# Norm sums, row additions and the normalising of v moved between engines and places in an eight-core streaming encoder

## The edit

It makes seven edits. (1) In layer 0 the norm sums of ("mix", 2) and ("ffn", 0) go from GpSimd to TensorE (`direct`), with the eight matmuls of each put between rows of the output projection. (2) In layer 2 the norm sum and the Ln/Exp of ("mix", 4) go from tile 1 to tile 2. (3) In the first MLP unit of even layers VectorE adds one row of the last tile and writes one row of the ("ffn", 1) norm in turn, where it did four additions, eight norm rows, four additions. (4) In odd layers GpSimd sums ("ffn", 0) before it waits for a weight load instead of after it. (5) The pooling weights have a semaphore of their own, so that the pooling matmuls no longer wait for the bias table. (6) The normalising of the v rows goes from VectorE to ScalarE, after copy 1 of Z (after copy 3 in tile 0 of layer 2), as scale times v plus bias; (7) for it VectorE computes one small bias, minus mean times rstd.

```diff
--- before.py
+++ after.py
@@ -385,6 +385,7 @@
     GM = cnt("gmask_landed", 16)
     TBL = cnt("table_cell_written")
     GWT = cnt("gate_weights_landed", 16)
+    PWT = cnt("pool_weights_landed", 16)
     LNT = cnt("lntab_landed", 16)
     STP = cnt("pool_state_landed", 16)
     STC = cnt("c_state_landed", 16)
@@ -435,6 +436,12 @@
         if l == 0:
             return ((0, 96, 32, 0), (32, 0, 128, 0), (160, 0, 128, 1), (288, 0, 128, 1))[gi]
         return ((0, 32, 96, 0), (96, 0, 128, 1), (224, 0, 128, 1))[gi]
+
+    def v_last(l, j):
+
+        if j == 0:
+            return (l, "vf", 1)
+        return (l, "vf5") if j == NT - 1 else (l, "vn", j, 3)
 
     def conv_cols(l, j):
         if j == NT - 1:
@@ -468,7 +475,7 @@
 
     def direct(l, which, j):
 
-        return which == "xe" or l % 2 == 0 and which == "ffn" and j == 1 or l == 0 and which == "mix" and j < 2 or which == "fin" and j in (0, NT - 1)
+        return which == "xe" or l % 2 == 0 and which == "ffn" and j == 1 or l == 0 and which == "mix" and j < 2 or l == 0 and (which, j) == ("ffn", 0) or l == 0 and (which, j) == ("mix", 2) or which == "fin" and j in (0, NT - 1)
 
     def sum_key(l, which, j):
         return (l, which, "sqd", j, KC - 1) if direct(l, which, j) else (l, which, "sq", j)
@@ -609,7 +616,7 @@
                 ins.then_inc(*GRP.inc((l, "rowsum", v)))
 
         def poolw(l, j, n):
-            slab_wait((l, "EC"))
+            w.wait_ge(PWT, l)
             for g in range(4):
                 b = newbank((l, "poolw", j, g), AEV, (l, "yb", j, g))
                 w.wait_ge(DMX, (l, "pooled", j, g))
@@ -643,14 +650,29 @@
                         ins = pe.matmul(PS(bank[(l, "Z", j, g)], 16, c0=T0), lhsT=RA(slot_of[(l, "Z")], k, g),
                                         rhs=hs(k, T0 + 3 * 512 + 80, 16), start=(k == 0), stop=(k == KC - 1))
                     ins.then_inc(*GRP.inc((l, "Zx", j, g)))
-            if (l, j) not in ((0, 1), (0, NT - 1)):
+            if (l, j) not in ((0, 1), (0, NT - 1), (2, 1)):
                 for which, i in even_squares(l, j, False):
                     norm(l, which, i)
-            if j > 0:
-                wout_even(l, j - 1, range(0 if (l, j) == (0, 1) else 4, 8))
-            if (l, j) in ((0, 1), (0, NT - 1)):
-                for which, i in even_squares(l, j, False):
-                    norm(l, which, i)
+            if (l, j) == (2, 2):
+                norm(l, "mix", 4)
+            if (l, j) == (0, NT - 1):
+                for k in range(4):
+                    norm_part(l, "ffn", 0, k)
+                for o in range(4, 8):
+                    wout_even(l, j - 1, range(o, o + 1))
+                    if o < 6:
+                        norm_part(l, "ffn", 0, 2 * o - 4)
+                        norm_part(l, "ffn", 0, 2 * o - 3)
+            elif (l, j) == (0, 1):
+                wout_even(l, 0, range(0, 2))
+                for k in range(4):
+                    norm_part(l, "mix", 2, k)
+                wout_even(l, 0, range(2, 6))
+                for k in range(4, KC):
+                    norm_part(l, "mix", 2, k)
+                wout_even(l, 0, range(6, 8))
+            elif j > 0:
+                wout_even(l, j - 1, range(4, 8))
             for c in range(4):
                 proj(l, "U", j, c, OUT0[l], AEV, (l, "u", j, c))
                 if late and c % 2 == 1:
@@ -665,7 +687,7 @@
             for gi in range(len(vgroups(l, j))):
                 o, i0, wd, v = gate_cols(l, j, gi)
                 nr = vrows(j, gi)
-                w.wait_ge(DMX, (l, "vn", j, gi))
+                w.wait_ge(AEV, (l, "vn", j, gi))
                 for h in range(8):
                     pp = (h % 2) * 64
                     ins = pe.matmul(PS(bank[(l, "ck", j, h // 2)], wd, pp, pp + 64, o), lhsT=VN(gi)[0:nr, h * 64:(h + 1) * 64],
@@ -968,29 +990,62 @@
                 nr = vrows(j, gi)
                 act.activation(out=BUF(gi)[0:nr], in_=PS(bank[(l, "V", j, gi)], 512, 0, nr), func=AF.Gelu_apprx_tanh).then_inc(*AEV.inc((l, "gel", j, gi)))
 
+        def v_norm(l, j):
+            ng = len(vgroups(l, j))
+            w.wait_ge(DMX, (l, "vb", j))
+            if l > 0 and j == 0:
+                w.wait_ge(GRP, (l - 1, "ff", 3, "mm", NT - 1, KC - 1))
+            if j > 0:
+                w.wait_ge(GRP, (l, "chunk", j - 1, len(vgroups(l, j - 1)) - 1))
+            for gi in range(ng):
+                nr = vrows(j, gi)
+                rs, bi = small[0:nr, 8 + gi:9 + gi], small[0:nr, 12 + gi:13 + gi]
+                act.activation(out=VN(gi)[0:nr], in_=BUF(gi)[0:nr], func=AF.Identity, scale=rs, bias=bi).then_inc(
+                    *AEV.inc((l, "vn", j, gi)))
+                if nr < P:
+                    w.wait_ge(GRP, (l, "U", 3, 3))
+                    act.activation(out=VROW5(), in_=segs(BUF(gi)[0:nr], 4), func=AF.Identity, scale=rs, bias=bi).then_inc(
+                        *AEV.inc((l, "vf5")))
+            if j == 0:
+                for vi in range(2):
+                    gi = ng - 2 + vi
+                    act.activation(out=VROW(l, vi), in_=segs(BUF(gi), 4), func=AF.Identity, scale=small[:, 8 + gi:9 + gi],
+                                   bias=small[:, 12 + gi:13 + gi]).then_inc(*AEV.inc((l, "vf", vi)))
+
         def even(l, j):
             i = l // 2
             n = span(j, OUT0[l])[1]
             ng = len(vgroups(l, j))
             if l == 0 or j > 0:
                 v_gelu(l, j)
-            if (l, j) != (0, 1):
+            if (l, j) == (0, NT - 1):
+                for k in range(4):
+                    square_k(l, "ffn", 0, k)
+            elif (l, j) != (0, 1):
                 for which, jj in even_squares(l, j, False):
                     squares(l, which, jj)
             for g in range(4):
                 if (l, j, g) == (0, 0, 2):
                     for k in range(0, 4):
                         square_k(l, "mix", 1, k)
-                if (l, j) == (0, 1) and g >= 2:
-                    for k in range(4 * g - 8, 4 * g - 4):
+                if (l, j, g) == (0, 1, 2):
+                    for k in range(KC):
                         square_k(l, "mix", 2, k)
+                if (l, j, g) == (0, NT - 1, 2):
+                    for k in range(4, KC):
+                        square_k(l, "ffn", 0, k)
                 zcopy(l, j, g)
+                if g == (1 if l == 0 or j > 0 else 3):
+                    v_norm(l, j)
             if (l, j) == (0, 0):
                 for k in range(4, KC):
                     square_k(l, "mix", 1, k)
                 rstd(l, "mix", 1)
-            for which, jj in even_squares(l, j, False):
-                rstd(l, which, jj)
+            if (l, j) == (2, 2):
+                rstd(l, "mix", 4)
+            if (l, j) != (2, 1):
+                for which, jj in even_squares(l, j, False):
+                    rstd(l, which, jj)
             if l > 0 and j == 0:
                 rstd(l, "mix", 3)
             table(AF.Gelu_apprx_tanh)
@@ -1002,7 +1057,7 @@
                     elif l > 0:
                         w.wait_ge(DMX, (l - 1, "act", 3, NT - 1, 7))
                 else:
-                    w.wait_ge(DMX, (l, "vf", c - 1 - (ng - 2)) if j == 0 and c - 1 >= ng - 2 else (l, "vn", j, c - 1))
+                    w.wait_ge(AEV, v_last(l, j))
                 act.activation(out=BUF(4 if c == 0 else c - 1, n), in_=PS(bank[(l, "U", j, c)], n),
                                func=AF.Gelu_apprx_tanh).then_inc(*AEV.inc((l, "u", j, c)))
             if (l, j) != (0, 0):
@@ -1360,6 +1415,10 @@
 
         def v_stats(l, j):
             ng = len(vgroups(l, j))
+            if j > 0:
+                w.wait_ge(AEV, v_last(l, j - 1))
+            elif l > 0:
+                w.wait_ge(AEV, v_last(l - 2, NT - 1))
             for gi in v_order(l, j):
                 nr = vrows(j, gi)
                 st = small[0:nr, 12 + gi * 6:12 + gi * 6 + 6]
@@ -1373,29 +1432,13 @@
             dve.tensor_scalar(out=small[:, 36:36 + ng], in0=mv[:, :, 1], scalar1=eps, scalar2=None,
                               op0=ALU.add).then_inc(*DMX.inc((l, "veps", j)))
 
-        def v_norm(l, j):
+        def v_bias(l, j):
             ng = len(vgroups(l, j))
+            mv = small[:, 0:2 * ng].rearrange("p (g t) -> p g t", t=2)
             w.wait_ge(VRS, (l, j))
-            if l > 0 and j == 0:
-                w.wait_ge(GRP, (l - 1, "ff", 3, "mm", NT - 1, KC - 1))
-            for gi in range(ng):
-                w.wait_ge(DMX, (l, "mv", j, gi))
-                if j > 0:
-                    w.wait_ge(GRP, (l, "chunk", j - 1, len(vgroups(l, j - 1)) - 1))
-                nr = vrows(j, gi)
-                mu, rs = small[0:nr, 2 * gi:2 * gi + 1], small[0:nr, 8 + gi:9 + gi]
-                dve.tensor_scalar(out=VN(gi)[0:nr], in0=BUF(gi)[0:nr], scalar1=mu, scalar2=rs, op0=ALU.subtract,
-                                  op1=ALU.mult).then_inc(*DMX.inc((l, "vn", j, gi)))
-                if nr < P:
```

(34 more changed lines are left out.)

## The computation

```python
def rms_norm(x, g):
    xf = x.astype(jnp.float32)
    y = xf * lax.rsqrt(jnp.mean(xf * xf, axis=-1, keepdims=True) + EPS)
    return (y * g.astype(jnp.float32)).astype(x.dtype)

def chunk_gating(u, v, w_s, b_s):
    n, t = v.shape[0], v.shape[1]
    nb = -(-t // A_BLOCK)
    pad = nb * A_BLOCK - t
    vp = jnp.pad(v, ((0, 0), (0, pad), (0, 0), (0, 0))).reshape(n, nb, A_BLOCK, A_HEADS, A_HEAD_DIM)
    cidx = jnp.arange(A_BLOCK) // CHUNK
    mask = (cidx[None, :] <= cidx[:, None]).astype(w_s.dtype)
    mixed = jnp.einsum("hij,nbjhc->nbihc", w_s * mask[None], vp)
    mixed = mixed + b_s.T[None, None, :, :, None]
    mixed = mixed.reshape(n, nb * A_BLOCK, A_HEADS, A_HEAD_DIM)[:, :t]
    return u * mixed

def even_mixer(h, pos0, hist_pool, w_in, w_out, a_w_s, a_b_s, a_ln_g, a_ln_b, b_pool_w, b_scale):
    n, t, _ = h.shape
    z = h @ w_in
    a = jax.nn.gelu(z[..., :2 * A_WIDTH])
    u = a[..., :A_WIDTH]
    v = layer_norm(a[..., A_WIDTH:], a_ln_g, a_ln_b)
    ya = chunk_gating(u.reshape(n, t, A_HEADS, A_HEAD_DIM), v.reshape(n, t, A_HEADS, A_HEAD_DIM),
                      a_w_s, a_b_s).reshape(n, t, A_WIDTH)
    xb_ext = jnp.concatenate([hist_pool.astype(z.dtype), z[..., 2 * A_WIDTH:]], axis=1)
    pooled = multiscale_pool(xb_ext, pos0).astype(h.dtype).reshape(n, t, B_GROUPS, B_GROUP_DIM)
    yb = jnp.einsum("ntgc,gcd->ntgd", pooled, b_pool_w).reshape(n, t, B_WIDTH) * b_scale
    y = jnp.concatenate([ya, yb], axis=-1) @ w_out
    return y, v, xb_ext[:, -POOL_HIST:]

...
for layer in range(DEPTH):
    h = rms_norm(x, norm_mix_g[layer])
    ...            # even_mixer or odd_mixer gives y
    x = x + y
    h = rms_norm(x, norm_ffn_g[layer])
    x = x + jnp.square(jax.nn.relu(h @ w_ff1[layer])) @ w_ff2[layer]
```

## Where the time went without the edit

| | |
|---|---|
| median of 3 runs | 3072.44 us |
| lowest, highest | 3069.15, 3615.04 us |
| the profiled execution's own time | 3072.01 us |
| its span on the slowest core (core 6) | 3070.3 us |
| span of the fastest core (core 3) | 3058.4 us |
| TensorE matmul busy | 2959.2 us (96%) |
| VectorE busy | 1732.3 us (56%) |
| ScalarE busy | 981.3 us (32%) |
| GpSimd busy | 548.4 us (18%) |
| mean granted TensorE clock | 0.988 to 0.992 |

### Its profile

One profiled execution on the slowest core, in us unless ns is written; L12 is line 12 of the kernel. 1 busy time (PEld: TensorE's weight loads), 2 busy tenths in 40 slices (PEclk: granted clock), 3 DMA queues, 4 the chain that ended last, 5 costly groups with the idle time before them and its releaser, 6 DMA issues.

```text
span 3070.3 us, 46366 instructions; the slowest of 8 cores (3058.4 to 3070.3 us)
## 1 busy us (share of the span) xinstructions
PE 2959.2 (96%) x15883; PEld 1431.3 (47%) x15883; DVE 1732.3 (56%) x2684; ACT 981.3 (32%) x1932; POOL 548.4 (18%) x469
## 2 busy tenths in 40 slices
PE   7889999999999999999999999999999999999998
PEld 3344445444344545445444445454444445445444
DVE  6887533347556773333686674343574667533347
ACT  4443111123553331111344431111346534211123
POOL 3223000013321220000331130000242213100012
PEclk9999999999999999999999999999999999999999
DMA  9042214041551303123030323041125303213013
GB/s 224 14 59 32 39 18 57 1 56 18 114 101 27 51 8 55 23 35 56 8 64 1 60 31 55 1 57 28 28 51 121 71 14 56 35 21 56 7 22 124
DMA packets 117970, 145.76 MB, mean 47 GB/s; under 512 B 12208, under 2 KB 90944, under 8 KB 117488
## 3 DMA queue, kind: packets, MB, share of 16 engines
q0 software_dynamic: 79360, 107.21, 22.7%
q1 hardware_dynamic: 38384, 35.58, 4.3%
HBM read 205.41 MB, written 11.90 MB: 71 GB/s over the span
## 4 chain that ended last, share of the span: by engine, by line
PE 82%; DVE 8%; issue 4%; DMA 2%; ACT 2%; POOL 1%; another core or an unknown queue 1%; SPq 0%; DVEq 0%; ACTq 0%; POOLq 0%
PE ps L827 31%; PE ps L793 30%; PE ps L598 11%; PE ps L688 3%; DVE h_sb L1276 3%; PE ps L709 2%; PE ps L627 2%; DVE ws L1692 2%; PE ps L699 2%; PE ps L725 1%; POOL acc L1799 1%; DMA ring<-w_in_odd 1%; DVE x_sb L1288 1%; DMA ring<-w_in_even 1%
## 5 line engine op out<-in xcount | busy, mean ns | idle before, releaser
L827 PE MATMUL ps<-ws,ring 128*128 128x512 bf16 (+5 forms) x5088 | 1036.1, 363 | 11.5 <-DVE x_sb L1288 5.9
L793 PE MATMUL ps<-h_sb,ring 128*128 128x512 bf16 (+5 forms) x5120 | 1034.1, 362 | 10.9 <-DVE ws L1476 10.9
L1288 DVE TENSOR_TENSOR x_sb<-ps,x_sb 128x512 f32<-128x512 f32 (+5 forms) x880 | 513.4, 639 | 625.8 <-PE ps L827 599.9
L1199 ACT ACTIVATE ws<-ps 128x512 f32<-128x512 f32 (+5 forms) x640 | 359.7, 562 | 1364.6 <-PE ps L793 1310.9
L793 PEld LDWEIGHTS ps<-h_sb,ring 128*128 128x128 bf16 x5120 | 501.1, 98 | 529.4 <-issue 14.1
L827 PEld LDWEIGHTS ps<-ws,ring 128*128 128x128 bf16 x5088 | 496.5, 98 | 537.6 <-issue 32.5
L1692 DVE TENSOR_TENSOR ws<-ws 128x512 bf16<-128x512 f32 (+3 forms) x624 | 466.6, 748 | 421.8 <-ACT ws L1199 420.8
L598 PE MATMUL ps<-h_sb,ring 128*128 128x512 bf16 (+7 forms) x2240 | 467.5, 365 | 14.4 <-DMA ring<-w_in_odd 6.0
L598 PEld LDWEIGHTS ps<-h_sb,ring 128*128 128x128 bf16 x2240 | 217.2, 98 | 249.7 <-issue 33.1
L1276 DVE SCALAR_TENSOR_TENSOR h_sb<-x_sb,ptab_sb,nrs 128x512 bf16<-128x512 f32 (+6 forms) x328 | 308.3, 971 | 20.7 <-ACT nrs L917 20.5
L1799 POOL TENSOR_TENSOR acc<-acc,sqb 128x512 f32<-128x512 f32 (+8 forms) x205 | 272.7, 1330 | 125.5 <-ACT sqb L881 108.0
(11 more groups left out here) (161 smaller groups left out, 1279.0 us busy)
## 6 DMA issues: line engine op xcount, KB each, us to landing
ring<-w_ff POOLq DMA_DIRECT2D x64, 1024.0 KB, 11.0
ws<-ws SPq DMA_DIRECT2D x96, 135.0 KB, 2.8
ring<-w_in_odd POOLq DMA_DIRECT2D x10, 1024.0 KB, 12.7
ring<-w_in_even POOLq DMA_DIRECT2D x6, 1024.0 KB, 16.0
yT<-x_sb SPq DMA_DIRECT2D x6, 1024.0 KB, 4.2
ring<-w_out_even POOLq DMA_DIRECT2D x4, 1024.0 KB, 29.6
x_sb<-xin POOLq DMA_DIRECT2D x2, 2048.0 KB, 50.2
ring<-w_out_odd POOLq DMA_DIRECT2D x4, 1024.0 KB, 14.2
```

What stands on the lines that cost most here:

```text
L793: ins = pe.matmul(PS(b, n), lhsT=RA(s, k, c % 4), rhs=hs(k, c0, n), start=(k == 0), stop=(k == KC - 1))
L827: ins = pe.matmul(PS(bs[o - o0], n), lhsT=RB(s, k % 4, o), rhs=ACTB(k, n), start=(k == 0), stop=(k == KC - 1))
L1199: act.activation(out=RT(q, n), in_=PS(bank[(l, "1", p, j, c)], n), func=AF.Relu).then_inc(*AEV.inc((l, "relu", p, j, c)))
L1288: dve.tensor_tensor(out=xs(o, c0, n), in0=PS(bank[(l, *name, "mm", j, o)], n), in1=xs(o, c0, n), op=ALU.add).then_inc(*XUP.inc((l, *name, ...
```

## Forecast, written ahead of the run

TensorE was taken as the bound, matmuls filling 2959 of 3070 us. Gains of 5.5 + 5 + 5 + 1 + 4 + 1 less 3 for 14 further matmuls gave 18.5 us, so about 3054 us, range 3042 to 3069.

## Timing with the edit

The kernel now needs 0.71% less time.

The changed kernel takes 3048.66 us, the median of four runs (3047.80 to 3050.56), against 3071.44 us for the kernel before. The ratio is 0.9929, with a 95% interval of 0.9910 to 0.9949: about 22 us, or 0.7%, faster.

The account below looks back on a forecast made before the run.

Parts of the forecast that it names:

- v off VectorE: Layer 0 mixer: normalising v on ScalarE instead of VectorE takes some 5 to 6 us off the 8.3 us wait; counted 5.5.
- the moved norm of tile 4: Layer 2, tile 1: moving this norm removes TensorE's 7.7 us wait for GpSimd's sum; VectorE returns some, counted 5 us.
- additions and norm rows in turn: Start of each even MLP: alternating them fills VectorE's idle time while rows arrive; counted 5 of 5.9 us.
- the clock: Stretches of lower granted clock after idle time: fewer stalls give back perhaps 4 us.
- The prediction's way to a slower kernel: ScalarE's v passes wait for VectorE's bias, delaying Z copies 2 and 3; 3 us in each of nine tiles, about 3095 us.
- The v pass on ScalarE: ScalarE needs about 0.6 us for a pass of that shape, against VectorE's 1.36 us a group in layer 0.
- The bias table: Its wait costs TensorE 2.1 us but sits beside loads that end later anyway; counted 1 us.

## Review

### Why the time was right and several of its terms were not

**The main cause: two orders, one on GpSimd and one on VectorE.** With these two edits alone in the kernel before, the time was 0.9943 of the kernel before's (0.9921 to 0.9966), or 17.5 us less, where the whole change brought 22. The first lets GpSimd sum squares before it waits for a weight load in the odd layers; put back as it was, it cost the changed kernel 7 us, with the odd mixers 288.2 and 280.2 us long instead of 281.8 and 275.4. The second takes row additions and norm rows in turn in the first MLP unit of even layers; put back as it was, it cost 8 us, and the unit of layer 0 went from 39.0 to 43.4 us, its length before the change.

**The total held, and that was luck.** 3054 us was forecast and 3048.66 measured, inside 3042 to 3069. But the sum came out near by errors of opposite sign: two terms of together 10.5 us (v off VectorE, the moved norm of tile 4) brought nothing in this kernel, an order that was not in the sum at all brought 7, and additions and norm rows in turn and the clock brought more than was counted.

**Step missed: the order of sum and load was priced at nothing.** The prediction listed only the waits of the even layers and gave no term to the odd ones. The profile before had the term. These are TensorE's waits there from 940 to 1075 us, in the mixer of layer 1, and layer 3 repeats them:

```profile
PE ps L598 <- ACT ws L1103: 2.5, 1, 2.5
PE ps L709 <- DVE mix L1626: 1.2, 1, 1.2
PE ps L709 <- DVE x_sb L1288: 0.6, 1, 0.6
```

The first is released by ScalarE, and that is why it was easy to pass by: the cause is two engines back. GpSimd stood idle for 43 us before it issued a load, ScalarE's squares stood still on their two buffers for 13.83 us, and so its copy for the gate, right behind them, came late. GpSimd's and ScalarE's timelines before:

```profile
972.93 0.91 POOL L1776 DMA_DIRECT2D ring<-w_ff  x1 [43.39 <-PE ps L699]
973.87 1.00 POOL L1799 TENSOR_TENSOR acc<-sqb 128x384 f32<-128x384 f32 x1
```

```profile
975.02 0.94 ACT L881 ACTIVATE sqb<-x_sb 128x384 f32<-128x384 f32 x2 [13.83 <-POOL acc L1799]
975.86 0.58 ACT L1095 ACTIVATE ws<-ps 128x512 f32<-128x512 f32 x1
```

On the fastest core of each trace the term measures 4 to 5 us a layer (284.8 to 280.2 us in layer 1, 279.3 to 274.8 in layer 3); by the ratios it is 7 us in all.

**Step mis-sized: additions and norm rows in turn.** Forecast 5 us, measured 8 us by the whole kernel's time and 10.9 us by stage time (43.4 to 39.0 and 43.9 to 37.4). The mechanism was right, the waits of 3.0 and 2.9 us for additions went to nothing and 0.5. But in layer 2 a norm sum waited 1.1 us for an addition too, and after these waits all eight cores of the kernel before have a stretch at half clock near 1775 us, where the changed kernel has none. On the slowest core TensorE was busy for 5.08 us of it, half of which is lost as an estimate. That makes about 6 of the 6.5 us of layer 2, and puts a part of the clock's gain, which had a term of its own, into this step.

**Step failed: relieving VectorE of v was to shorten layer 0 by 5 to 6 us.** The wait at the end of that mixer did shrink, from 8.3 to 6.3 us, but with v put back on VectorE it was 6.4. The 1.36 us a pass that was to be saved was not the pass's own length. In tile 4 of layer 0, the tile that ends in the wait, the four passes took 1208 to 1291 ns in the kernel before, while GpSimd was adding squares; in the changed kernel with v put back on VectorE, where TensorE still does the (ffn, 0) sum, the four passes of that tile took 527 to 798 ns, with GpSimd adding nothing. Timeline of GpSimd before, under those slow passes (190.7 to 194.2 us), and then the passes in the kernel with v on VectorE:

```profile
190.54 4.69 POOL L1799 TENSOR_TENSOR acc<-acc,sqb 128x416 f32<-128x416 f32 x4
```

```profile
L1418 DVE TENSOR_SCALAR ws<-ws,small x4: 527/537/798, 186.0 to 187.6; 128x512 bf16<-128x512 f32 x3, 64x512 bf16<-64x512 f32 x1
```

The Trainium skill, in "SBUF — State Buffer", section "Who interferes with whom", says that VectorE and GpSimd share one pair of ports as an exclusive lock: an operation of VectorE in a two-port mode, which tensor_scalar can enter, or one of GpSimd, whichever starts first, holds it for the whole instruction and blocks the other. The trace agrees: 1.2 to 1.3 us beside a GpSimd that adds, about 0.53 us without it. The prediction was right that these passes stood on the way to the 8.3 us wait. The chain of work that ends it holds, in the kernel before:

```profile
193.02 2.35 DVE ws L1387 x2
195.45 1.34 DVE h_sb L1391
```

But with the norm sums of layer 0 on TensorE they are off it: the chain then runs, with v on either engine, from the rows of the output projection through the last pooling, the eight norm rows and the gating products, and no v pass is on it. So v's move had nothing left to save there. What it would bring with the sums still on GpSimd was not tried.

**Step failed: the move of the norm of tile 4 in layer 2 was to leave 5 us.** Taken by itself that was right, about 7 us by stage time: with v on VectorE the mixer of layer 2 is 183.2 us with it and 190.2 us without. But the move of v to ScalarE gave it all back (190.0 us in the changed kernel). In tile 0 of that layer ScalarE waits for VectorE's small bias, which stands behind pooling and row additions, then makes five v passes, and only then the Ln that frees a PSUM bank for TensorE. ScalarE's timeline there, after, and TensorE's next projection:

```profile
1570.43 2.22 ACT L1003 ACTIVATE ws<-ws,small 128x512 bf16<-128x512 f32 x3 [5.57 <-DVE small L1440]
1572.56 1.50 ACT L1012 ACTIVATE h_sb<-ws,small 128x512 f32<-128x512 f32 x2
1574.08 1.28 ACT L886 ACT_TABLE_LOAD   x1
1575.38 0.20 ACT L886 ACTIVATE small<-small 128x1 f32<-128x1 f32 x1
1575.49 0.67 ACT L936 ACTIVATE nrs<-ps,small 128x512 f32<-128x512 f32 x1
```

```profile
1576.30 2.51 PE L605 MATMUL ps<-h_sb,ring 128*128 128x352 bf16 x8 [7.94 <-ACT nrs L936]
```

Putting the Ln first took that wait away and another of 6.6 us came, for the GELU behind the same v passes; 3 us came out. A part of the wait is VectorE's own: two tiny operations on the way to the bias took 2.09 and 1.98 us instead of about 0.2, beside two operations of GpSimd:

```profile
1559.47 2.09 DVE L1396 TENSOR_TENSOR s<-ws,ptab_sb 128x16 f32<-128x16 f32 x1
1561.66 1.98 DVE L1401 TENSOR_TENSOR h_sb<-s,ws 128x16 bf16<-128x16 f32 x1
```

```profile
1559.32 4.28 POOL L1886 TENSOR_TENSOR ring<-ring,mix 128x1024 bf16<-128x1024 bf16 x2 [5.39 <-DMA ring<-wTs]
```

VectorE meets the same two operations in the kernel before and in that with v on VectorE (1.9 to 2.3 us there, instead of 0.26 and 0.42 for operations of the pooling), and no run takes them away, so what that would give is not known. The prediction's way to a slower kernel was near: v passes that wait for VectorE's bias and hold back what stands behind them on ScalarE. But it expected the Z copies to be held back, at 3 us in each of nine tiles; what was held back was an Ln in one tile, at 7 us. In all other tiles together the v passes waited 3.1 us for that bias.

**The v pass on ScalarE** was taken as about 0.6 us, from a GELU of that shape. It measures 0.80 us:

```profile
L1003 ACT ACTIVATE ws<-ws,small x39: 797/799/813, 33.9 to 1715.3; 128x512 bf16<-128x512 f32 x37, 64x512 bf16<-64x512 f32 x2
```

The v pass takes both scale and bias from columns of a tile and the GELU takes neither; no run here separates the two. The Trainium skill, in "ScalarE: Activation LUTs", section "What ACT_TABLE_LOAD costs", gives 280 ns plus 0.833 ns an element with a column as bias, and about 93 ns for each further column; an estimate from that for 512 elements is 799 ns, and the trace agrees. No instruction in the trace waits for a v pass directly; the loss is the one in layer 2's tile 0.

**Term mis-sized: the clock.** Forecast 4 us. From the trace before to that after, the time at half clock fell from 65 to 38 us a core, and TensorE was busy for 41 and 21 us of it (medians of the eight cores). Near 1784 us of the kernel before, matmuls of 352 columns start every 293 ns at half clock and every 149 ns right after it, so half of that busy time is lost, and the clock gave back about 10 us as an estimate, of the 26 us by which the median span of the cores fell. TensorE's busy time agrees: it fell by 6.8 us in the median, although 14 matmuls of about 0.2 us came to it. These 10 us are not on top of the steps above but inside their stage times. With the two orders alone 5 of them came.

**Small term.** The bias table (1 us forecast) traded a wait of 2.1 us for one of 3.5 us for the pooling weights on the core shown; what the layer 0 mixer gained in all is 3.1 us. How these divide between the pooling signal and the norm sums was not tried.

### What to carry to other kernels

Look for the engine that stands in a wait it could have put off: a load's issue in front of a sum held GpSimd for 43 us and reached TensorE two engines later as waits of 2.5 us and less. When an operation's mean is over twice its shortest, ask what runs beside it before counting its removal as a gain; emptying the other engine may bring the same. And before moving work to an idle engine that runs in order, list what stands behind the new place and what the work waits for: 33% busy did not keep ScalarE from being the knot of one tile. Last, a stall costs more than its length where the clock falls behind it: about 10 of the 26 us between the two traces are clock.

### What the runs showed of the hardware

VectorE's tensor_scalar on 128x512 ran in about 0.53 us alone and in 1208 to 1291 ns beside GpSimd additions.

Short stretches at half clock (1.2 GHz) come and go between cores and kernels in code that no edit touches. In the trace before, four cores have one near 771 us and three near 907 us, in the mixer of layer 1; on the slowest core they come right after TensorE waited 2.3 and 2.9 us for DMAs. Other cores, and most cores of the trace after, have none. With the waits themselves they spread the length of that mixer over 5 us between the cores of one trace. That is why its 281.8 us in the changed kernel and 285.5 with the two orders alone, though no other edit acts there, cannot be told apart.

The four kernels that were measured together on one chip (the changed kernel with the sum behind the load again, with additions and norm rows in blocks again, with the Ln ahead of the v passes, and with v on VectorE again) also have stretches of 4 to 15 us at a granted clock of 0.81 on all their cores, near 65, 1035 and 2525 us; the four other traces have none. The latter two lie in the first MLP units of layers 1 and 3, which are about 1.9 us longer in these traces. The first lies in the mixer of layer 0; from its length and clock it costs that mixer 1 to 3 us as an estimate, so layer 0 can be compared between these four kernels and the others only to that.
